# A decoder block on eight cores: B's gate columns taken out of round V and set beside attention, with longer lags and six slots used once

## The chip, the cores and the metric

The kernel runs on the 8 cores of one Trainium2 chip. Each core has TensorE (PE, with its weight loads as PEld), VectorE (DVE), ScalarE (ACT), GpSimd (POOL) and SyncE (SP), which run on their own instruction streams and meet at semaphores; 16 DMA engines bring data into a core's on-chip memory. There is no exchange between the cores: each one computes the output of its own 64 of the 512 tokens and reads all weights for it. The metric is the device time in microseconds (us) of the slowest core.

## The reference

One layer of a hybrid decoder block, on x of 512 x 2048 in float32:

```
xn   = rms_norm(x, pre_mix_g);  proj = xn @ w_in            # 2048 x 10800
oa   = hgrn2(q, f, i, g)                                    # mixer A: gated linear recurrence, 8 heads
ob   = nsa(q, kc, vc, ks, vs, kw, vw, gates)                # mixer B: compressed + selected + window attention
ya   = oa @ w_proj_a;  yb = ob @ w_proj_b
mix  = (sigmoid(merge_a) * ya + sigmoid(merge_b) * yb) @ w_out
h    = x + rms_norm(mix, post_mix_g)
out  = h + rms_norm((silu(hn @ w_gate) * (hn @ w_up)) @ w_down, post_ffn_g),  hn = rms_norm(h, pre_ffn_g)
```

merge_a and merge_b are the last 4096 columns of proj. The columns of merge_b (2048) are "B's gates": in the kernel they are four blocks of 512 columns, mb0 to mb3. They are needed only where the two mixers are merged, long after attention.

## The kernel before

All weights come to a core as one stream of 512 *units* of 128 x 1024 float32 (512 KB). `weight_stream` writes the order once, and every engine walks the same list `STREAM`; what an engine does beside a unit hangs on the unit's name and number. A unit is called by its block and its place in it: ("V", 7) is V7, ("mb1", 6) is mb1,6. There are three kinds:

- *Rounds* C, F0, F1, K, V (8 units each) are products over all 512 tokens. Their weights are split into a high and a low part: ACT writes w_hi (L1017, `split_hi`), DVE writes w_lo over the raw unit (L1360, `split_lo`), and PE makes 24 products of 512 columns per unit. The list ROUNDS says which *own blocks* (products over the core's own 64 tokens, PE reads the raw unit) stand between the units of a round, and how many units of them after each.
- *Own blocks* behind the rounds: AFTER_ROUNDS (mb2, mb3), then pb (projection of B), pa (projection of A), o (w_out), and the blocks g, u and d of the feed-forward part, to the end.
- X and I: 8 and 16 units between mb3 and pb3. For each of 16 tiles of 128 columns, `weigh_x` multiplies x by the matrix of A's attention (12 products), and `project` multiplies the result by I. An X unit serves two tiles; a pb unit stands behind each of the first twelve I.

An own block of 8 units gathers in one PSUM bank (bank 4). ACT takes it out (`take_own`, own_out, L1044), PE turns it in four small products (`turn`, "own_out, consts"), ACT takes that. The next block's first unit waits until the bank was taken.

Attention of B is 16 *steps*, one for half of a head pair. STEP_AT gives each a place in the stream: mb1,6, mb1,7, each unit of mb2 and mb3, and X0 twice. At step k PE first weighs the values of step k - VALUE_LAG, turns the probabilities of step k - TURN_LAG (L555), then makes score k in bank 6. DVE takes its maximum (negmax, L1475), ACT the exponential (probs, L1077), and DVE scales the probabilities (L1485) behind the maximum of the next step. Score k waits for the exponential of k-1, which still reads bank 6. The lags are 2 and 4.

In the first five units of round V a level of mixer A's chunk recurrence and the rotation of a head's keys go along: ACT writes decays, DVE multiplies them in (`decayed`), keeps the last level's result (`keep`, L1459, L1470), and rotates keys (L1608 to L1611). PE makes the level and the rotation at the start of the next unit. At DECAYED_AT, `past` adds 112 small products, whose results are split in four parts at PARTS_AT (att_hi, att_lo).

Where a unit lands is planned ahead, when the kernel is built, and the plan is what the change touches most. There is a ring of *slots*. A load takes the slot at the head of the ring and waits until PE is done with the unit that was there (`load`, L426 to L435; the wait at L402 is the one for direct units). The ring has 9 slots during the rounds; 16 more come when V7 is done (X_FREE), 11 more when X0 is done (HEADS_FREE), 4 when I15 is done (Y_FREE). Six of the eleven are needed by others later: `retired_by` takes them out of the ring so that their last reader lies before pa2 or o0. SP issues the loads strictly in the stream's order, so one load that waits holds all behind it.

POOL loads g_post and x_own over retired slots (L496, L498).

Of the kernel before, what the change touches and what calls it, by code (L numbers as in the profile page):

```python
# [57 lines left out]
Z_AT = 129.8125  # L58
# [9 lines left out]
)  # L68
AFTER_ROUNDS = ["mb2", "mb3"]
ROUND_NAMES = [r[0] for r in ROUNDS]  # L70

FILLERS = ["pb0", "pb1", "pb2", "pb3"]
# [1 line left out]
OWN_BANK = {b: 4 - (n + 1) % 2 for n, b in enumerate(FILLERS)}  # L74
OWN_BLOCKS = [b for r in ROUNDS for b in r[1] if b[:2] != "w1"] + AFTER_ROUNDS + FILLERS
LATE = ["pa0", "pa1", "pa2", "pa3"]
# [13 lines left out]
def weight_stream():  # L90
# [7 lines left out]
    assert not rest  # L98
    stream += [(b, q) for b in AFTER_ROUNDS for q in range(8)]
    for d in range(DT):  # L100
# [14 lines left out]
STREAM = weight_stream()  # L115
AT = {s: u for u, s in enumerate(STREAM)}
# [13 lines left out]
def turn_places():  # L130

    places = {}
    for n, b in enumerate(OWN_BLOCKS):
# [5 lines left out]
        elif after:  # L139
            places[after[0][0], after[0][1], 1] = b  # L140
        elif b == AFTER_ROUNDS[-1]:
            places["I", 0, 0] = b
# [3 lines left out]


TURN_AT = turn_places()
TURN_LAG, VALUE_LAG = 2, 4
STEPS = 2 * PAIRS  # L150

STEP_AT = {place: n for n, place in enumerate(
    [("mb1", 6), ("mb1", 7)] + [(b, q) for b in AFTER_ROUNDS for q in range(8)] + [("X", 0), ("X", 0, 1)])}

PARTS = ["cmp0", "cmp1", "q"]

SPLIT_AT = {("V", 4): ["k0"], ("V", 5): ["q", "k1"], ("V", 6): ["k2", "k3"]}

DECAYED_AT, SIGMOID_AT = ("mb1", 7), ("I", 1)
PARTS_AT = [("mb3", 1), ("mb3", 2), ("mb3", 4), ("mb3", 5)]  # L160

SPREAD_AT = [("o0", q, 0) for q in (4, 5, 6, 7)] + [("g3", q, 0) for q in (4, 5, 6, 7)]

X_FREE = ("V", 7)
HEADS_FREE, Y_FREE = ("X", 0), ("I", 15)

V_PRE, V_PREF, V_AN, V_L0, V_L1, V_B1K, V_B1V, V_N = 0, 16, 32, 40, 48, 56, 58, 60
K_ID, K_SUM, K_ROT, K_LEV, K_CM, K_C01, K_QC, K_QS, K_CC, K_SC, K_M01, K_N = (
# [3 lines left out]
def hybrid_block(nc, w, x_t, x_tok, x_own, w_gate, vecs, consts, mask, rope_k, pe, w2, b2, g_post, g_postf, out):  # L172
    with ExitStack() as ctx:
# [9 lines left out]
        slot_at = [4 * (SPLIT_RING + r) for r in range(RAW_BASE)]  # L183
        handed_back = {}
        for reader, places in ((X_FREE, [48 + 4 * r for r in range(16)]),
                               (HEADS_FREE, [Z_AT + kb for kb in (28, 32, 36, 40, 52, 56)] + [121] + [Z_AT + kb for kb in (44, 48, 68, 72)]),
                               (Y_FREE, [0, 4, 8, 112])):
            handed_back[AT[reader]] = list(range(len(slot_at), len(slot_at) + len(places)))
            slot_at += places

        retired_by = {slot_at.index(Z_AT + kb): AT[s] for kb, s in (
            (28, ("pa2", 0)), (32, ("pa2", 0)), (36, ("o0", 0)), (40, ("o0", 0)), (52, ("o0", 0)), (56, ("o0", 0)))}
        raw = [at(f"w_raw{r}", [P, UNIT], F32, kb) for r, kb in enumerate(slot_at)]

        low = [at(f"w_lo{r}", [P, UNIT], F32R, kb) for r, kb in enumerate(slot_at)]
# [181 lines left out]
        last, uses = {}, {RAW_BASE + n: loads for n, (s, loads) in enumerate(small_loads)}  # L377
        ring = list(range(RAW_BASE))


        freed_by = {r: reader for reader, slots in handed_back.items() for r in slots}
        for u in range(len(STREAM)):
            for reader in [v for v in handed_back if v <= u - len(ring)]:
                ring = handed_back.pop(reader) + ring
            r = ring.pop(0)
            if u + len(ring) < retired_by.get(r, len(STREAM)):
                ring.append(r)
            slot_of.append(r)
            before.append(last.get(r))
            uses[r] = uses.get(r, 0) + 1  # L390
            use_of.append(uses[r])
            last[r] = u
# [5 lines left out]
        def wait_unit(engine, u):  # L398

            engine.wait_ge(unit_done, u + 1)  # L400
            if DIRECT[u]:
                engine.wait_ge(even_done, DIRECT_NO[u] + 1)  # L402
# [49 lines left out]
        @block.gpsimd  # L452
        def _(pool):
            pool.dma_start(pe2[:], pe).then_inc(cmp_in, 16)
            pool.dma_start(w2s[:], w2).then_inc(cmp_in, 16)
            pool.dma_start(b2s[:], b2).then_inc(cmp_in, 16)
            def add_squares(g):
                if g <= 2:
                    pool.drain()
                    pool.tensor_tensor(XS[:, 2 * g:2 * g + 2, :], XS[:, 2 * g:2 * g + 2, :], XS[:, 2 * g:2 * g + 2, :], ALU.mult)  # L460
                    pool.drain()
                else:
                    pool.wait_ge(sq_done, g - 2)
                if not g:
                    return
                o = pool.tensor_tensor(XS[:, 0:2, :], XS[:, 0:2, :], XS[:, 2 * g:2 * g + 2, :], ALU.add)
                if g == 3:
                    o.then_inc(half_summed, 1)
                else:
                    pool.drain()  # L470


            for g in range(8):
                k = slice(2 * g, 2 * g + 2)
                pool.wait_ge(x_in[g], 16)
                if g == 0:
                    pool.wait_ge(vec_in, 16)
                gain = vec[:, V_PRE + 2 * g:V_PRE + 2 * g + 2].unsqueeze(2).to_broadcast([P, 2, OWN])
                pool.tensor_tensor(XO[:, k, :], XS[:, k, PAST:T], gain, ALU.mult).then_inc(xo_ready, 1)
                if g <= 2:  # L480
                    pool.wait_ge(x_lo, 2 * g + 2)
                    add_squares(g)
                if g == 4:
                    add_squares(3)

            pool.wait_ge(kd_ready, 8)
            for x in range(2):
                pool.dma_start(KD[x][DH:P, 0::2, 0:T], KD[x][0:DH, 0::2, 1:T + 1]).then_inc(kd_in, 16)
                pool.dma_start(KD[x][0:DH, 1::2, 1:T + 1], KD[x][DH:P, 1::2, 0:T]).then_inc(kd_in, 16)

            pool.wait_ge(unit_done, AT["w1v", 3] + 1)
            pool.dma_start(kcs[:], rope_k).then_inc(kcs_in, 16)

            gp_slots, xr_slots = list(retired_by)[0:2], list(retired_by)[2:4]
            wait_unit(pool, max(last[r] for r in gp_slots))
            pool.dma_start(GP[0:1], g_post).then_inc(gp_in, 16)  # L496
            wait_unit(pool, max(last[r] for r in xr_slots))
            pool.dma_start(XR[:], x_own).then_inc(xr_in, 16)  # L498

            pool.wait_ge(m_ready, 4)  # L500
            pool.dma_start(GPF[0:1], g_postf).then_inc(gpf_in, 16)
# [501 lines left out]
        def _(act):  # L1003
# [106 lines left out]
            def take_weighed(d):  # L1110
# [4 lines left out]
                if d < 2:  # L1115
                    wait_unit(act, AT[AFTER_ROUNDS[-1], 7])
                else:
# [41 lines left out]
            def side(name, q):  # L1159
# [84 lines left out]
                for what in SPLIT_AT.get(here, []):  # L1244
                    if what == "q":
                        round_queries()
                    else:
                        round_keys(int(what[1]))
                if here in PARTS_AT:
                    round_att(PARTS_AT.index(here))  # L1250
                if here == ("X", 0):
# [97 lines left out]
        def _(dve):  # L1349
# [145 lines left out]
            def side(name, q):  # L1495
# [148 lines left out]
                for what in SPLIT_AT.get(here, []):  # L1644
# [8 lines left out]
                    else:  # L1653
# [3 lines left out]
                        tt(KS[1][kv][0:DH], Kb[DH:P, kv, :], KS[1][kv][DH:P].bitcast(F32), SUB).then_inc(ks_ready, 1)  # L1657
                if here in PARTS_AT:
                    rest_att(PARTS_AT.index(here))
# [208 lines left out]
```

## Time and profile before

| what | us |
|---|---|
| median of 3 runs (lowest, highest) | 987.77 (987.0, 989.46) |
| the profiled execution | 986.56 |
| its span on the slowest core (5) | 984.8 |
| spans of the eight cores | 979.4 to 984.8 |
| PE busy, core 5 | 870.4 (88%) |
| DVE, ACT, POOL busy | 241.8, 207.9, 28.2 |
| read from memory | 275.03 MB, 280 GB/s over the span |

The page cuts the span into 40 slices; a digit is the busy share in tenths. A window gives busy time per engine between two times, then the clock granted to PE (1.00 is full), the mean busy share of the DMA engines and the rate in GB/s. A line of the timeline begins with the start and the duration; brackets at its end hold the idle time before it and what ended it. In a line of waits, the three numbers are the total, how many, and the longest. SPq is SP's queue, which issues loads. A busy time of PE overstates what a product costs, since products overlap: the distance between two starts is the better measure.

### The profile page before, as it was taken

The page shows a single profiled execution, that of the slowest core. Times are in us where ns is not written, and L with a number is a line of the kernel's source. Part 1 is how long each engine was busy: PE and PEld are TensorE (multiplying, and loading weights), DVE is VectorE, ACT ScalarE, POOL GpSimd, SP SyncE. Part 2 cuts the span into 40 slices and gives each one's busy share as a digit, 9 for nine tenths or more (in the row PEclk, how much of TensorE's full clock was granted, in tenths as well). Part 3 has the DMA queues.
Part 4 walks back from the last instruction along what each step waited for, and adds up shares of the span by engine and source line. Part 5 has one row for each costly group of instructions (what it writes and reads, how often), then busy time and mean ns, then how long its engine had stood idle before and what let it go on. Part 6 is the DMA issues. An engine that isn't in the chain of part 4 may idle for free.

```text
span 984.8 us, 11326 instructions; the slowest of 8 cores (979.4 to 984.8 us)
## 1 busy us (share of the span) xinstructions
PE 870.4 (88%) x4475; PEld 445.1 (45%) x4475; DVE 241.8 (25%) x415; ACT 207.9 (21%) x337; POOL 28.2 (3%) x29
## 2 busy tenths in 40 slices
PE   8999999999999999889999999887777777776775
PEld 7666875565666675556664343322121222111110
DVE  5757333324346443530012020000000000000001
ACT  3623432112232233544221221010000001000000
POOL 5400000000000000000000000000000000000000
PEclk9999999999999999999999989999999999999998
DMA  8957558888966459939979999999999999999995
GB/s 260 324 177 233 192 182 241 270 279 267 286 228 217 148 191 295 341 116 312 340 230 321 326 333 324 340 320 341 321 344 322 337 322 330 339 324 336 327 339 190
DMA packets 77572, 277.36 MB, mean 282 GB/s; under 512 B 8768, under 2 KB 8816, under 8 KB 77456
## 3 DMA queue, kind: packets, MB, share of 16 engines
q1 hardware_dynamic: 76800, 274.38, 85.2%
q0 software_dynamic: 720, 2.26, 0.9%
q8 instruction: 36, 0.59, 0.2%
q14 instruction: 16, 0.13, 0.0%
HBM read 275.03 MB, written 0.52 MB: 280 GB/s over the span
## 4 chain that ended last, share of the span: by engine, by line
PE 45%; DMA 35%; DVE 2%; ACT 1%; issue 1%; DVEq 0%; SPq 0%; ACTq 0%
PE ps L506 44%; DMA w_raw<-in_w 35%; PE ps L555 1%; DVE negmax L1475 1%; DVE probs L1485 0%; DVEq L1355 0%; SPq L435 0%; DVE y L1756 0%; ACT w_hi L1017 0%; ACT probs L1077 0%; DVE rsum L1483 0%; DVE w_lo L1360 0%; ACT junk L1152 0%; ACT own_out L1044 0%; PE ps L734 0%
## 5 line engine op out<-in xcount | busy, mean ns | idle before, releaser
L506 PE MATMUL ps<-w_raw,h_gained 128*64 128x512 f32 x704 | 182.3, 619 | 50.2 <-DMA w_raw<-in_w 49.6
L506 PE MATMUL ps<-w_raw,hidden 128*64 128x512 f32 x352 | 95.1, 616 | 39.7 <-DMA w_raw<-in_w 38.3
L1360 DVE TENSOR_TENSOR w_lo<-w_raw,w_hi 128x1024 fp32r<-128x1024 f32 x56 | 77.4, 1383 | 183.4 <-ACT w_hi L1017 183.1
L506 PEld LDWEIGHTS ps<-w_raw,h_gained 128*64 128x64 f32 x704 | 39.8, 137 | 174.6 <-DMA w_raw<-in_w 121.5
L506 PE MATMUL ps<-w_raw,own_x 128*64 128x512 f32 x448 | 107.6, 604 | 0.0
L506 PE MATMUL ps<-x_hi,w_hi 128*128 128x512 f32 x256 | 104.7, 415 | 2.9 <-ACT w_hi L1017 2.4
L506 PE MATMUL ps<-x_lo,w_hi 128*128 128x512 f32 x256 | 99.0, 391 | 0.0
L506 PE MATMUL ps<-x_hi,w_lo 128*128 128x512 f32 x256 | 98.7, 390 | 0.0
L1017 ACT ACTIVATE w_hi<-w_raw 128x1024 fp32r<-128x1024 f32 x56 | 59.2, 1057 | 152.0 <-DMA w_raw<-in_w 132.2
L506 PEld LDWEIGHTS ps<-w_raw,hidden 128*64 128x64 f32 x352 | 17.9, 134 | 115.4 <-DMA w_raw<-in_w 95.1
L506 PEld LDWEIGHTS ps<-x_hi,w_hi 128*128 128x128 f32 x256 | 48.9, 191 | 29.3 <-issue 15.9
L1713 DVE TENSOR_SCALAR up_out<-ps,rstd_h 128x512 f32<-128x512 f32 x11 | 8.3, 751 | 213.1 <-PE ps L506 213.1
L506 PEld LDWEIGHTS ps<-x_hi,w_lo 128*128 128x128 f32 x256 | 48.1, 188 | 10.6
L506 PEld LDWEIGHTS ps<-x_lo,w_hi 128*128 128x128 f32 x256 | 48.4, 189 | 8.8
L506 PEld LDWEIGHTS ps<-w_raw,own_x 128*64 128x64 f32 x448 | 27.5, 136 | 50.1 <-issue 50.1
L1314 ACT ACTIVATE own_out<-ps,rstd_h 128x512 f32<-128x512 f32 x11 | 7.6, 688 | 179.1 <-PE ps L506 179.1
L506 PEld LDWEIGHTS ps<-consts,own_out 128*128 128x128 f32 (+1 forms) x280 | 33.0, 185 | 17.7 <-issue 14.5
L506 PE MATMUL ps<-consts,own_out 128*128 128x64 f32 (+1 forms) x280 | 35.4, 270 | 0.0
L506 PE MATMUL ps<-w_raw,merged 128*64 128x512 f32 x128 | 31.3, 597 | 0.0
L1332 ACT ACTIVATE own_out<-ps 128x512 f32<-128x512 f32 x4 | 2.4, 597 | 131.8 <-PE ps L506 131.8
L1734 DVE TENSOR_TENSOR y<-ps,g_postf 64x512 f32<-64x512 f32 x4 | 2.7, 682 | 102.8 <-ACT junk L1152 102.8
L506 PE MATMUL ps<-w_hi,x_hi 128*128 128x512 f32 x64 | 27.2, 425 | 0.0
(285 smaller groups left out, 853.7 us busy)
## 6 DMA issues: line engine op xcount, KB each, us to landing
w_raw<-in_w SPq DMA_DIRECT2D x504, 512.0 KB, 18.2
x_in<-in_x_t SPq DMA_DIRECT2D x8, 512.0 KB, 13.8
w_raw<-in_x_tok SPq DMA_DIRECT2D x8, 512.0 KB, 14.1
cmp_in_k<-cmp_in_k POOLq DMA_DIRECT2D x2, 256.0 KB, 5.1
cmp_in_v<-cmp_in_v POOLq DMA_DIRECT2D x2, 256.0 KB, 7.2
rope_k<-in_rope_k POOLq DMA_DIRECT2D x1, 512.0 KB, 6.9
x_own<-in_x_own POOLq DMA_DIRECT2D x1, 512.0 KB, 6.3
out<-y SPq DMA_DIRECT2D x4, 128.0 KB, 2.3
```

The source lines that it names most:

```text
L506: return nc.tensor.matmul(o, l, r, start=start, stop=stop, skip_group_check=True)
L555: o = nc.tensor.transpose(ps[:, 5, c * P:(c + 1) * P], PB[k % 3][:, c * P:(c + 1) * P], ident)
L1017: act_fn(whi[n % SPLIT_RING][:], raw[r][:], ACT.Copy).then_inc(hi_ready, 1)
L1314: act_fn(og[j % 2][:], ps[:, 4 * (j % 2), :], ACT.Identity, scale=rh[:]).then_inc(gate_out, 1)
L1332: act_fn(ob[j % 2][:], ps[:, j % 2, :], ACT.Copy).then_inc(d_out, 1)
L1360: tt(low[r][:], raw[r][:], whi[p][:].bitcast(F32), SUB).then_inc(lo_ready, 1)
L1475: nc.vector.tensor_reduce(negmax[:, k % 4:k % 4 + 1], ps[:, 6, :], AX.X, MAX, negate=True).then_inc(max_ready, 1)
L1713: ts(ou[j % 2][:], ps[:, 4 * (j % 2) + 1, :], rh[:], None, MUL).then_inc(up_out, 1)
L1734: tt(Y[:, j * T:(j + 1) * T], ps[0:OWN, 2 + j % 2, :], GPF[:, j * T:(j + 1) * T], MUL).then_inc(d_gained, 1)
```

## The change

- Round V has no own blocks any more. AFTER_ROUNDS holds mb0 to mb3, all 32 units behind V7.
- The steps stand at every second unit of mb0, mb1 and mb3, at each unit of mb2, and once at X0: 21 places. The lags are 3 and 5. Attention's `past` moves to mb0,2 and its parts to mb1.
- The six slots that used to retire (now `passing`) are outside the ring. They become free with the others when X0 is done, but each serves one unit only: pa2,2 to pa3,3.
- Slots that are handed back join the ring as soon as the slot at its head would wait for that reader or a later one.
- POOL loads g_post when PE is done with pa2,3 and x_own when it is done with pa3,1.

The number of units, products and bytes stays.

```diff
@@ ROUNDS, AFTER_ROUNDS @@
-    ("V", ("mb0", "mb1"), (2, 2, 2, 2, 2, 2, 2, 2)),
+    ("V", (), (0, 0, 0, 0, 0, 0, 0, 0)),
 )
-AFTER_ROUNDS = ["mb2", "mb3"]
+AFTER_ROUNDS = ["mb0", "mb1", "mb2", "mb3"]
@@ lags, steps @@
-TURN_LAG, VALUE_LAG = 2, 4
+TURN_LAG, VALUE_LAG = 3, 5
 STEP_AT = {place: n for n, place in enumerate(
-    [("mb1", 6), ("mb1", 7)] + [(b, q) for b in AFTER_ROUNDS for q in range(8)] + [("X", 0), ("X", 0, 1)])}
+    [(b, q) for b in AFTER_ROUNDS for q in range(8) if q % 2 or b == "mb2"] + [("X", 0)])}
-DECAYED_AT, SIGMOID_AT = ("mb1", 7), ("I", 1)
-PARTS_AT = [("mb3", 1), ("mb3", 2), ("mb3", 4), ("mb3", 5)]
+DECAYED_AT, SIGMOID_AT = ("mb0", 2), ("I", 1)
+PARTS_AT = [("mb1", 0), ("mb1", 2), ("mb1", 4), ("mb1", 6)]
+FIRST_PASSING = ("pa2", 2)
@@ slots @@
-                               (HEADS_FREE, [Z_AT + kb for kb in (28, 32, 36, 40, 52, 56)] + [121] + [Z_AT + kb for kb in (44, 48, 68, 72)]),
+                               (HEADS_FREE, [121] + [Z_AT + kb for kb in (44, 48, 68, 72)]),
-        retired_by = {slot_at.index(Z_AT + kb): AT[s] for kb, s in (
-            (28, ("pa2", 0)), (32, ("pa2", 0)), (36, ("o0", 0)), (40, ("o0", 0)), (52, ("o0", 0)), (56, ("o0", 0)))}
+        passing = [len(slot_at) + n for n in range(6)]
+        slot_at += [Z_AT + kb for kb in (28, 32, 36, 40, 52, 56)]
@@ the plan @@
+        freed_by.update({r: AT[HEADS_FREE] for r in passing})
         for u in range(len(STREAM)):
-            for reader in [v for v in handed_back if v <= u - len(ring)]:
+            for reader in [v for v in handed_back if v <= last.get(ring[0], -1)]:
                 ring = handed_back.pop(reader) + ring
-            r = ring.pop(0)
-            if u + len(ring) < retired_by.get(r, len(STREAM)):
+            if 0 <= u - AT[FIRST_PASSING] < len(passing):
+                r = passing[u - AT[FIRST_PASSING]]
+            else:
+                r = ring.pop(0)
                 ring.append(r)
@@ gpsimd @@
-            wait_unit(pool, max(last[r] for r in gp_slots))
+            wait_unit(pool, AT[FIRST_PASSING] + 1)
             pool.dma_start(GP[0:1], g_post).then_inc(gp_in, 16)
-            wait_unit(pool, max(last[r] for r in xr_slots))
+            wait_unit(pool, AT[FIRST_PASSING] + 3)
```

On PE, at the start of attention, right behind V7, this stood in a row before (own_x: own units; q_a, k_rest: `past`; mask, keys: a score; probs: the turning of probabilities):

```order
L506 MATMUL ps<-mask_bf,ident_bf 128x512
L506 MATMUL ps<-keys_hi_over_lo_220,q_hi_first 128x512
L506 MATMUL ps<-keys_hi_over_lo_220,q_lo 128x512
L506 MATMUL ps<-w_raw_49,own_x 64x512 x2
L555 MATMUL ps<-consts,probs_230 128x128 x4
L506 MATMUL ps<-mask_bf,ident_bf 128x512
L506 MATMUL ps<-keys_lo_over_hi_224,q_hi_first 128x512
L506 MATMUL ps<-keys_lo_over_hi_224,q_lo 128x512
L506 MATMUL ps<-w_raw_50,own_x 64x512 x2
```

and this stands there now:

```order
L510 MATMUL ps<-mask_bf,ident_bf 128x512
L510 MATMUL ps<-keys_hi_over_lo_220,q_hi_first 128x512
L510 MATMUL ps<-keys_hi_over_lo_220,q_lo 128x512
L510 MATMUL ps<-w_raw_56,own_x 64x512 x2
L510 MATMUL ps<-w_raw_57,own_x 64x512 x2
L559 MATMUL ps<-consts,probs_229 128x128 x4
L510 MATMUL ps<-mask_bf,ident_bf 128x512
L510 MATMUL ps<-keys_lo_over_hi_224,q_hi_first 128x512
L510 MATMUL ps<-keys_lo_over_hi_224,q_lo 128x512
L510 MATMUL ps<-w_raw_49,own_x 64x512 x2
L510 MATMUL ps<-w_raw_58,own_x 64x512 x2
```

Score 2 and score 3 are shown in both. Two own units stand between them instead of one, and score 3 is preceded by the probabilities of step 0 (probs_229) instead of step 1 (probs_230).

On SP, the loads of o0,2 to o0,6 were before (w_raw and a slot's number; the slots count from 49 on, so w_raw_67 is slot 18 and w_raw_80 slot 31):

```order
L435 DMA w_raw_65<-in_w 128x1024 [waits even_half_done,unit_done]
L435 DMA w_raw_66<-in_w 128x1024 [waits even_half_done,unit_done]
L435 DMA w_raw_67<-in_w 128x1024 [waits even_half_done,unit_done]
L435 DMA w_raw_80<-in_w 128x1024 [waits even_half_done,unit_done]
L435 DMA w_raw_81<-in_w 128x1024 [waits even_half_done,unit_done]
```

and now pa2,1 to o0,1 are:

```order
L440 DMA w_raw_52<-in_w 128x1024 [waits even_half_done,unit_done]
L440 DMA w_raw_83<-in_w 128x1024 [waits unit_done]
L440 DMA w_raw_84<-in_w 128x1024 [waits unit_done]
L440 DMA w_raw_85<-in_w 128x1024 [waits unit_done]
L440 DMA w_raw_86<-in_w 128x1024 [waits unit_done]
L440 DMA w_raw_87<-in_w 128x1024 [waits unit_done]
L440 DMA w_raw_88<-in_w 128x1024 [waits unit_done]
L440 DMA w_raw_53<-in_w 128x1024 [waits unit_done]
```

Before, the jump from w_raw_67 (o0,4, whose slot pb2,1 had) to w_raw_80 (o0,5, whose slot I12 had) is where six slots have left the ring: the wait reaches back 36 units for o0,4 and 30 for o0,5. Now the six loads of w_raw_83 to w_raw_88 wait for X0 alone, and the next one for a unit 36 back.

On ACT, in round V, before (w_hi: the split of a V unit; decay: a level of mixer A):

```order
L1069 ACTIVATE decay_q<-prefix 128x256
L1070 ACTIVATE decay_k<-suffix 128x256
L1064 ACTIVATE merge_gates_a<-ps 128x256
L1017 ACTIVATE w_hi_129<-w_raw_49 128x1024
L1069 ACTIVATE decay_q<-prefix 128x256
L1070 ACTIVATE decay_k<-suffix 128x256
```

and now:

```order
L1021 ACTIVATE w_hi_129<-w_raw_54 128x1024
L1073 ACTIVATE decay_q<-prefix 128x256
L1074 ACTIVATE decay_k<-suffix 128x256
L1068 ACTIVATE merge_gates_a<-ps 128x256
L1021 ACTIVATE w_hi_130<-w_raw_55 128x1024
L1073 ACTIVATE decay_q<-prefix 128x256
L1074 ACTIVATE decay_k<-suffix 128x256
```

The split of V2 (w_hi_129) stood behind the decays and the gates of V0; now it stands ahead of them, and V3's behind. A split waits until PE is done with the split unit three before it (K7 for V2, V0 for V3). So ACT now comes to the decays of V0 behind K7's end and to those of V1 behind V0's, one unit later than before.

## Rows read from the trace of the kernel before

**Rows 1.** The page, section 2: busy tenths in 40 slices of 24.6 us.
```profile
PE   8999999999999999889999999887777777776775
...
DMA  8957558888966459939979999999999999999995
```

**Rows 2.** The chain of waits: first long piece of a load.
```profile
608.40 21.56 DMA w_raw<-in_w
```

**Rows 3.** Windows: busy us by engine, PEclk, DMA share, GB/s.
```profile
298.10:368.20 70.10, 70.10 (x360) 48.85 (x358) 33.91 (x59) 18.68 (x31) 0.00 (x0) 1.00 0.53 190
368.20:440.40 72.20, 64.77 (x627) 38.53 (x627) 31.38 (x81) 31.76 (x64) 0.00 (x0) 1.00 0.77 256
...
500.00:520.00 20.00, 18.45 (x132) 11.84 (x130) 2.69 (x7) 4.97 (x15) 0.00 (x0) 1.00 0.69 189
520.00:600.00 80.00, 78.79 (x368) 32.52 (x366) 12.39 (x26) 16.59 (x37) 0.49 (x1) 0.96 1.01 330
```

**Rows 4.** Timeline: X5's load; I12's product; o0,5's load; then SP's waits.
```profile
440.37 0.33 SPq L435 DMA_DIRECT2D w_raw<-in_x_tok  x1
...
501.70 1.09 PE L506 MATMUL ps<-w_raw,weighed_x 128*64 128x128 f32 x16
...
502.87 29.15 SPq L435 DMA_DIRECT2D w_raw<-in_w  x23
...
SPq L402 <- PE ps L506: 39.5, 23, 14.5
```

**Rows 5.** DMA view, 490 to 540 us: 40 slices of 1.25 us.
```profile
GB/s 305 308 318 285 351 369 418 413 279 154 79 233 193 0 164 252 3 26 242 292 305 243 302 262 256 321 377 331 256 393 229 318 262 318 377 324 341 383 341 344
```

**Rows 6.** Timeline of PE: next product, a turn, two own units, four.
```profile
505.72 1.09 PE L506 MATMUL ps<-w_raw,weighed_x 128*64 128x128 f32 x16
...
513.42 1.10 PE L506 MATMUL ps<-consts,own_out 128*128 128x64 f32 x8
...
518.53 1.94 PE L506 MATMUL ps<-w_raw,oa 128*64 128x512 f32 x8 [1.55 <-DVE oa L1672]
...
521.43 3.65 PE L506 MATMUL ps<-w_raw,oa 128*64 128x512 f32 x16
```

**Rows 7.** Timeline of a V step: ACT's split, DVE's first and last work.
```profile
302.92 1.05 ACT L1017 ACTIVATE w_hi<-w_raw 128x1024 fp32r<-128x1024 f32 x1
...
304.00 1.23 DVE L1360 TENSOR_TENSOR w_lo<-w_raw,w_hi 128x1024 fp32r<-128x1024 f32 x1 [2.30 <-ACT w_hi L1017]
...
308.25 0.06 DVE L1459 MEMSET level_wait<- 128x1 f32 x1 [1.52 <-PE ps L506]
...
309.35 0.70 DVE L1608 TENSOR_TENSOR ps<-ps,rope_k 128x512 f32<-128x512 f32 x1 [0.58 <-PE ps L506]
...
310.83 0.69 DVE L1611 TENSOR_TENSOR keys<-keys,ps 128x512 f32<-128x512 f32 x1
```

**Rows 8.** The page, section 6: issues, KB each, median us to landing.
```profile
x_own<-in_x_own POOLq DMA_DIRECT2D x1, 512.0 KB, 6.3
```

**Rows 9.** PE's waits in attention: us in total, times, longest.
```profile
PE ps L555 <- DVE probs L1485: 4.7, 9, 1.6
PE ps L555 <- ACT own_out L1044: 1.2, 1, 1.2
PE ps L506 <- ACT own_out L1044: 1.2, 1, 1.2
```

**Rows 10.** Timeline of a step with its waits: max, exponential, turn.
```profile
378.50 0.69 DVE L1475 TENSOR_REDUCE negmax<-ps 128x1 f32<-128x512 f32 x1 [2.14 <-PE ps L506]
...
379.23 0.69 ACT L1077 ACTIVATE probs<-ps,negmax 128x512 f32<-128x512 f32 x1 [1.00 <-DVE negmax L1475]
...
380.21 0.63 PE L555 MATMUL ps<-consts,probs 128*128 128x128 f32 x4 [0.74 <-DVE probs L1485]
```

**Rows 11.** Core 4: the window of the hole, its slices of 1.25 us.
```profile
500.00:520.00 20.00, 18.45 (x124) 11.31 (x124) 3.45 (x8) 4.45 (x15) 0.00 (x0) 1.00 0.72 235
...
GB/s 344 341 324 259 161 85 157 223 23 282 125 3 272 148 75 288 102 357 383 416 397 383 275 223 334 338 275 275 318 275 285 292 324 334 383 357 377 328 370 334
```

More of the change, by code:

```diff
@@ L492, in _ @@
             pool.dma_start(kcs[:], rope_k).then_inc(kcs_in, 16)
-            gp_slots, xr_slots = list(retired_by)[0:2], list(retired_by)[2:4]
-            wait_unit(pool, max(last[r] for r in gp_slots))
+            wait_unit(pool, AT[FIRST_PASSING] + 1)
             pool.dma_start(GP[0:1], g_post).then_inc(gp_in, 16)
-            wait_unit(pool, max(last[r] for r in xr_slots))
+            wait_unit(pool, AT[FIRST_PASSING] + 3)
             pool.dma_start(XR[:], x_own).then_inc(xr_in, 16)
```

## The prediction

> **What bounds the kernel now.** Start with the slices of the page [rows 1]. PE is at 9 tenths of nearly every slice up to the 25th (615 us) and falls to 7 after it, while DMA has holes in the first half (3, 4, 5, 6 tenths); the last is the 7 of the 21st slice, and from the 22nd (517 us) on it stands at 9. So there are two regimes, and the chain of waits says where they meet: its first long piece of a load starts at 608 us [rows 2]; ahead of that it is PE, behind it loads of w_raw nearly without a break. The reader should not stop there. In the second regime the end is a line: the time at which loads stop having holes, plus the bytes that are left, over the rate. The windows give both [rows 3]: 330 GB/s at a DMA share of 1.00 or more from 520 us on, but 0.69 and 189 GB/s between 500 and 520. The last hole is there, 80 us before the chain names a DMA. What counts is (a) when the loads after attention may start, and (b) what is lost between that point and 520 us. Work saved on PE after that point buys nothing.
>
> (a) Loads from X5 on wait for the reader ("X", 0). SP issues X5 at 440.37 [rows 4], so PE ended X0 then; I call this time tX. Up to it PE is the bound: busy for 70.10 of the 70.10 us of round V, and 64.77 of the 72.20 us of attention [rows 3]. (b) The ring in before.py holds 36 loads after tX: X5 to o0,4 are 36 loads; o0,5 is the first to come after six slots have been retired, and waits for I12, 30 places back. SP waits 14.5 us in one piece and issues again at 502.87, where I12's product is through (501.70 plus 1.09) [rows 4]. The slices around it show the price: GB/s of 79, 0, 3 and 26 [rows 5].
>
> **The change, part by part.** All sums are in the profiled execution's own time (986.56 us, of which 984.8 are the span); the median of the three runs is 987.77, so 1.2 us more.
>
> *Round V without own units.* An own unit is 4 matmul records; four in a row take 3.65 us and two 1.94 [rows 6], so one more costs 0.86. Fourteen units (mb0 and mb1,0 to 5) and the turn of mb0 (1.10 [rows 6]) leave the round: 14 x 0.86 + 1.0 = 13 us, and V7 ends near 355 instead of 368.2. Nothing is saved: they come back after V7. On PE this is a move at zero, if the round's other work still fits. A V step shrinks from about 9.3 (70.1 us less the short last steps) to about 7.5 us. In it ACT must make w_hi (1.05), then DVE w_lo, the decays of a level, its keep and three passes over a head's keys: from 304.00 to 311.52, of which 1.52 and 0.58 are waits for PE, so 5.4 us of work [rows 7]. That is 1.1 + 5.4 = 6.5 us in a row from the step's start, since ACT's split now stands two V units ahead and waits for the V unit just ended. That is under 7.5, so I take 0; the bounds are 0 and, should a microsecond and a half a step be missing, 12.
>
> *SP in the round.* Nine slots now hold V0 to V7 and beyond early, and 136 (mb1,0) is the first load that needs V7. It is asked for at 355 and PE wants it after eight units, four scores and the past product, some 18 us later; under light traffic 512 KB land in 6.3 us [rows 8]. Hidden. From there DMA needs 48 units x 1.59 = 76 us up to pb2,1 (0.524 MB at 330 GB/s), so it is just ready when PE ends mb3, near 430: as before, 24 loads of the next stage are in when X0 ends.
>
> *Attention with a lag of 3 and 5.* PE's 7.4 us of idle time in it are, by the waits, 4.7 us for probs from DVE (nine times), 1.2 + 1.2 for own_out [rows 9], the rest small. At the old lag, turn(k-2) needs the probabilities that DVE weighs right after the maximum of step k-1, and one own unit is too short a cover: at 380.21 PE had waited 0.74 [rows 10]. At lag 3 they are a step older: this goes. What is left is that score k needs the exponential of k-1, about 1.5 us after the score's end (378.50 + 0.69, then to 379.92); two units (1.7), or one with a turn and values, cover it. The wait at block ends stays: a block's first unit needs bank 4 taken by ACT behind the exponential, 1.2 each [rows 9]. In before.py two such ends lie in attention; now three (mb0, mb1, mb2 each end on a step). Idle after: 3 x 1.2 = 3.6. Gain 7.4 - 3.6 = 3.8 us, with bounds of 0 (rival A) and 6 (two of the three block ends covered). The probabilities' parts (att_hi, att_lo) now stand in mb1, between steps two units apart; before, they delayed the last steps of mb3. So tX becomes 436.6.
>
> *Slots.* After tX the ring has 30 slots, not 36, and six passing slots serve pa2,2 to pa3,3 once without waiting for anything but X0. o0,0 then waits for X4, 36 back, and o1,7 to o2,3 for I15. PE's pace is 4.02 us for an I with its two sums (501.70 to 505.72 [rows 4, 6]), plus 0.86 for a pb unit: 4.9 us for 2.5 loads, which need 4.0. DMA gains about 0.9 us per I on PE. Tightest is the 24th load after X5, pa2,1, which waits for pb1,3: I12 ends 62.4 after tX, so I7 at 62.4 - 5 x 4.88 = 38.0 and pb1,3 at 38.9, and the load would land at 45.2; DMA's own line (6.3 [rows 8] + 24 x 1.59) says 44.5. So at most 1 us is lost, then six loads pass freely. o0,5 waits for X5 (done about 51 after tX) and stands on DMA's line at 63.5: the 14.5 us wait is gone. The loads behind I15 (71 + 6.3 = 77 against 79 on the line) are clear too. So the hole of 500 to 520 closes. Its price by bytes is (330 - 189)/330 x 20 = 8.5 us, by engine share 0.31 x 20 = 6.2 us [rows 3]; the other cores lose less by bytes (235 GB/s on core 4 [rows 11]). I take 7.5 less 1.0 for the tight place: 6.5, with bounds of 3 (half of the share's price, if the rate drops once nobody pauses) and 9. The bytes of x_own, now loaded behind pa3,1 rather than in the hole, are inside the byte count.
>
> Core 5 reads 369, 418 and 413 GB/s just before its hole [rows 5], in the slices in which core 4 falls to 85, 157 and 223 [rows 11]. The Trainium skill (HBM Reference, Specifications (TRN2)) says that the two cores of a pair share one memory domain, and that a core alone streams faster than its share; the trace agrees with its 418. By that rule what one core loses its neighbour partly gains, and the term would be the pair's mean, (8.5 + 5.8)/2 = 7.1, instead of 8.5.
>
> *POOL.* g_post now waits for pa2,3 and x_own for pa3,1. PE first uses g_post in o0,4: eight own units (7 us) and two turns (2 us) after pa2,3, while 6.3 us were enough for a bigger load [rows 8]. If it came late, PE would wait, but PE may be 9 units (14 us) later there before a slot is missed. Zero.
>
> Sum: 986.56 - 3.8 - 6.5 = 976.3, and 977.5 as a median: my forecast.
>
> **The rivals.**
> A. Attention does not get shorter: something else (splits, bank 4, ACT's queue) takes the place of the probs wait. For it: ACT has 31.76 busy us there [rows 3]. Against: 4.7 of 7.4 us name probs. Then only the slots pay: 987.8 - 6.5 = 981.3.
> B. The hole does not close: with 30 slots the loads fall behind earlier, between pa0 and pa2, and a lower rate takes the rest. For it: the tight place above. Against: slices at 0 and 3 GB/s are missing requests, not a slow memory. Then 987.8 - 3.8 = 984.0.
> C. Slower: round V becomes bound by the serial ACT-DVE chain, and PE waits at level or rotation in each step. It decides from a chain of 7.5 us on; eight steps must each lose over 1.3 us (a chain of 8.8) to eat 10.3 us. At a chain of 9.3 us, as long as a step is today, it is 8 x 1.8 = 14 us late, less 10.3: 991.5. Against: 6.5 us from the rows, and DVE's busy time in the round is 33.91 of 70.10 us [rows 3].
> D. The gain is larger: both terms at their good ends (6 and 9): 972.8. It is the low end of my own range.
>
> **How the numbers follow.** Forecast with D 0.70 (its own range 973 to 980), A 0.14, B 0.09, C 0.07. The band of no change is 984.8 to 990.7 (0.3%). A is faster; B, at 984.0, is faster in most of its width and within the band in the rest; C is half within the band, half slower. As several small steps must all hold, I move a little to each side: faster 0.86, same 0.08, slower 0.06. The range of 8 in 10 takes the forecast and A, and the near part of B: 973.5 to 983.5.
>
> **What would show it.** Round V: PE without idle time and V7's end near 355 (a wait of PE for decays, keys or w_lo there speaks for C). Attention: no waits of PE for probs, three of about 1.2 us for own_out; X5 issued near 436.5. No wait of SP over about 8 us after X5; a DMA share over 0.95 from there on, with at most a small dip near 480; and the last load 10 us earlier at an unchanged 330 GB/s. PE should be caught by DMA later than at 608, near 620. The prediction is wrong if X5 is issued at 440 or later, if a hole shows between 470 and 520, or if the rate in the tail falls below 325 GB/s once no core pauses.

## The result and the profile after

The changed kernel takes 977.69 us (median of 4 runs) against 987.86 us for the kernel before (4 runs). The ratio is 0.9893, with a 95% interval of 0.9874 to 0.9913, so 8.6 to 12.4 us are gone. The forecast was 977.5 us with a range of 973.5 to 983.5. The profiled execution took 977.29 us, and its slowest core, core 2, spans 975.5 us. In some executions the cores of one die run at a lower granted clock and take longer; the ratios leave these out and the medians do not, so go by the ratios.

Slices of the page, 24.4 us each, to lay beside [rows 1]:
```profile
PE   8999999999999999999999999997777777776774
...
DMA  8947447878765249989999999999999999999995
```
The reader is to see two things. The 7 of the 21st slice is a 9. The holes of the first half have moved: in the 14th and 15th slices (round V) DMA stands at 2 and 4 where it stood at 4 and 5, and from the 16th on it is at 8 or 9, where the 18th and the 21st stood at 3 and 7.

The windows, with the columns of [rows 3]: round V, attention, up to 500 us, the place of the old hole, and the two stretches behind it.
```profile
298.10:355.60 57.50, 57.50 (x307) 45.11 (x305) 34.32 (x60) 17.82 (x29) 0.00 (x0) 1.00 0.31 109
355.60:437.90 82.30, 78.53 (x690) 42.65 (x691) 31.55 (x81) 32.72 (x65) 0.00 (x0) 1.00 0.94 314
437.90:500.00 62.10, 62.10 (x424) 42.40 (x423) 6.13 (x5) 20.30 (x29) 0.00 (x0) 1.00 0.95 312
500.00:520.00 20.00, 18.45 (x128) 11.31 (x124) 3.33 (x8) 4.61 (x15) 0.00 (x0) 1.00 1.00 339
520.00:600.00 80.00, 78.79 (x366) 31.92 (x364) 12.35 (x27) 16.21 (x36) 1.54 (x3) 0.96 1.00 328
600.00:940.00 340.00, 262.83 (x1090) 71.36 (x1086) 13.91 (x24) 18.41 (x35) 0.00 (x0) 0.99 1.00 330
```
PE is busy for all 57.50 us of round V. In attention it idles for 82.30 - 78.53 = 3.8 us, where it idled for 7.4. Between 500 and 520 us core 2 reads 339 GB/s, where core 5 read 189 in the trace of before, at a share of 1.00 instead of 0.69. The tail's rate is what it was, 330 GB/s.

The start of round V (the first product of V0), the issue of X5, and the waits of PE and of SP (us in total, times, longest):
```profile
300.30 0.50 PE L510 MATMUL ps<-w_hi,x_hi 128*128 128x512 f32 x1
...
437.93 0.33 SPq L440 DMA_DIRECT2D w_raw<-in_x_tok  x1
...
PE ps L510 <- ACT own_out L1048: 3.7, 3, 1.3
...
SPq L407 <- PE ps L510: 42.4, 34, 3.6
```
The row of PE is its only wait between 298 and 438 us. The row of SP is for 437.9 to 530 us: its longest wait there is 3.6 us (5.8 in the row of its other wait), where it was 14.5 [rows 4].

The issue of X5 at 437.93 looks like a gain of only 2.4 us on the 440.37 of [rows 4]. Here a reader must take care. Each trace is of its own slowest core, and core 2 of this run came to round V later: V0's first product stands at 300.30, and at 298.75 in the trace of before. From V0's first product to X5's issue it is 137.6 us now and 141.6 before. That is the gain, 4.0 us. From X5's issue to the end of the span it is 537.6 us now and 544.4 before, 6.8 us less. I use these two distances in all that follows. The first is the same to 0.2 us on all eight cores of a run, and in kernels that do not differ before X5 also on different chips; e1 below is the one exception. The second differs by 2 to 5.5 us over the cores of one run, as it holds each core's rate. As a mean of the eight cores it is 543.1 us before and 536.4 now, 6.7 less.

The chain of waits (start, us), to lay beside [rows 2]:
```profile
428.13 85.67 PE ps L510 x592
...
576.38 59.99 PE ps L510 x296
636.37 20.38 DMA w_raw<-in_w
```
PE now hands over to the loads at 636 us, not 608. Up to there the chain is PE nearly without a break, and the end is still set by bytes.

### The profile page after: what moved, and what is told of

The parts are those of the page before. It is cut to its first block, busy times and chain, and to the rows that moved or that the text cites. A ratio compares the mean times of both kernels' runs of the same rounds, so it can differ in the third digit from the quotient of the medians.

```text
span 975.5 us, 11326 instructions; the slowest of 8 cores (968.5 to 975.5 us)
## 1 busy us (share of the span) xinstructions
PE 869.7 (89%) x4475; PEld 447.6 (46%) x4475; DVE 240.5 (25%) x415; ACT 207.9 (21%) x337; POOL 28.9 (3%) x29
## 4 chain that ended last, share of the span: by engine, by line
PE 51%; DMA 32%; DVE 1%; ACT 0%; issue 0%; SPq 0%; DVEq 0%; ACTq 0%
PE ps L510 50%; DMA w_raw<-in_w 32%; PE ps L559 1%; DVE y L1760 0%; ACT own_out L1048 0%; SPq L440 0%; ACT junk L1156 0%; PE ps L738 0%; DVE h L1701 0%; DVE oa L1676 0%; DVE oa L1674 0%; DVE y L1738 0%; DVE h L1732 0%; DVEq L174 0%; ACT own_out L1336 0%
## 5 line engine op out<-in xcount | busy, mean ns | idle before, releaser
L510 PE MATMUL ps<-w_raw,h_gained 128*64 128x512 f32 x704 | 179.5, 619 | 44.1 <-DMA w_raw<-in_w 43.4
L1364 DVE TENSOR_TENSOR w_lo<-w_raw,w_hi 128x1024 fp32r<-128x1024 f32 x56 | 71.9, 1286 | 199.8 <-ACT w_hi L1021 199.6
```

The source lines that it names most:

```text
L510: return nc.tensor.matmul(o, l, r, start=start, stop=stop, skip_group_check=True)
L1364: tt(low[r][:], raw[r][:], whi[p][:].bitcast(F32), SUB).then_inc(lo_ready, 1)
```

## The experiments

After the result my theory was the prediction's own account: the gain is 4 us from the lag, before X5, and 6.5 us from the slots, behind it, and the two add up. The rivals were that the gates' new places, two units to a step, shorten attention and not the lag; that the place of PE's work matters behind X5 too; and that what the prediction called the tight place is the memory's rate and no matter of slots. The kernels ran on three more occasions on three chips: e1 to e4 where the kernel before took 985.0 us, e5 to e8 where it took 985.8, and e9, e10 and the changed kernel again where it took 985.6. So each is judged by its ratio to before on the same chip and occasion. The last two columns are read from the slowest core of each profiled execution, and between chips the last one also holds the chips' own difference.

| kernel | median us | ratio to before (95%) | V0 to X5 | X5 to end |
|---|---|---|---|---|
| before | 987.86 | 1 | 141.6 | 544.4 |
| after | 977.69 | 0.9893 (0.9874 to 0.9913) | 137.6 | 537.6 |
| after, again | 984.64 | 0.9897 (0.9881 to 0.9912) | | |
| e1, gates and slots, old lags | 976.78 | 0.9915 (0.9897 to 0.9933) | 139.0 | 536.8 |
| e2, gates and lags, old slots | 980.37 | 0.9952 (0.9936 to 0.9968) | 137.7 | 538.7 |
| e3, slots alone | 978.58 | 0.9936 (0.9921 to 0.9952) | 141.6 | 536.1 |
| e9, lags alone | 981.63 | 0.9958 (0.9944 to 0.9971) | 137.6 | 542.4 |
| e4, PE 10.9 us late before X0 | 985.96 | 1.0009 (0.9999 to 1.0019) | 148.4 | 536.4 |
| e5, PE 10.9 us late behind X0 | 981.10 | 0.9955 (0.9935 to 0.9975) | 137.7 | 540.2 |
| e10, PE 4.5 us late behind X0 | 974.97 | 0.9898 (0.9883 to 0.9914) | 137.7 | 536.0 |
| e6, passing slots from pa0,2 | 973.62 | 0.9882 (0.9862 to 0.9902) | 137.6 | 534.7 |
| e7, bank waited for behind the score | 970.25 | 0.9853 (0.9834 to 0.9872) | 133.2 | 534.2 |
| e8, e6 and e7 | 970.02 | 0.9837 (0.9817 to 0.9856) | 133.0 | 534.1 |

**The changed kernel again.** It was timed once more beside e9 and e10.

> The changed kernel itself, unaltered, timed on this chip, to stand beside the edits of it on the same chip. If the ratios of different chips may be compared: 0.989 of the kernel before, as when it was first measured (0.9893), so near 975 here. With it the price of each edit is read again.

Measured: 0.9897. The two measurements of the change agree to 0.4 us.

**e1: the old lags in the new order.**
```
-TURN_LAG, VALUE_LAG = 3, 5
+TURN_LAG, VALUE_LAG = 2, 4
```


> The changed kernel with one thing undone: TURN_LAG and VALUE_LAG are 2 and 4 again; places, slots and stream stay. Theory L (the lag removed PE's wait for the probabilities, as the prediction's sum has it): the wait for probs comes back at 4 to 5 us in all, X5 is issued about 4 us later than in the changed kernel, and the time is 981 to 982. Theory P (the places did it: two own units, 1.7 us, or one unit with values already cover what probs take, so the lag hardly matters): PE waits for probs 1 to 2 us in all, at steps of mb2, and the time is 978 to 979.5.

PE's waits between 275 and 445 us (us in total, times, longest):
```profile
PE ps L510 <- ACT own_out L1048: 4.2, 3, 1.9
PE ps L559 <- DVE probs L1489: 1.4, 4, 0.5
PE ps L510 <- DVE k_decayed L1452: 1.0, 1, 1.0
```
Only 1.4 of the 4.7 us of waits for probs [rows 9] came back, and on this core, core 5, X5 is 1.4 us later behind V0 than in the changed kernel. With two units between steps, PE is covered nearly as well at the old lag. The ratio is 0.0018 to 0.0022 above that of the changed kernel (1.8 to 2.2 us, inside the intervals), so the lag is not shown to be worth the 4 us that I gave it here.

Core 5 is not all, though. The distance from V0 to X5 is 139.0 us on cores 0, 1, 5 and 7, but 140.4 on cores 2, 4 and 6 and 141.8 on core 3, with nearly the same waits. What differs is the granted clock of PE. From 380 to 400 us on core 5, then on core 3:
```profile
380.00:400.00 20.00, 17.84 (x163) 10.01 (x162) 9.73 (x25) 9.12 (x19) 0.00 (x0) 1.00 1.00 337
380.00:400.00 20.00, 18.12 (x132) 9.67 (x128) 8.86 (x23) 8.50 (x18) 0.00 (x0) 0.83 1.01 334
```
Cores 2, 4 and 6 stand at 0.91. On core 3 the clock is at the lower of its two levels (0.50, 1.2 GHz) from 392 to 395 us, shortly after PE had stood idle for 1.9 us at the end of a block. Core 5 had the same wait and kept the full clock, so what decides between the two is open. In the changed kernel and in the kernel before, all eight cores show 1.00 in this window. As a mean of the eight cores e1's distance is 139.9 us, so the lag is worth 2.3 us there, in waits and in clock, and this agrees with the times.

**e9: the lags alone, in the old order** (one step more before mb2, as the third lag needs).
```
-TURN_LAG, VALUE_LAG = 2, 4
+TURN_LAG, VALUE_LAG = 3, 5
-    [("mb1", 6), ("mb1", 7)] + ...
+    [("mb1", 5), ("mb1", 6), ("mb1", 7)] + ...
```


> The kernel before with lags of 3 and 5 and one more place for a step ahead of the others (mb1,5, still in round V); old slots, mb0 and mb1 in round V. Theory Q (the lag removes the waits for probs wherever steps stand beside one own unit): of 4.7 us of waits for probs at most 1.5 stay, X5 is issued 3 to 4 us earlier, and as the hole at 500 to 520 stays and moves along with it, the time is 3 to 4 us under the kernel before. Rival P (the places do it): waits for probs of 3 us or more stay and the gain is under 1.5 us.

PE's waits between 275 and 445 us:
```profile
PE ps L555 <- ACT own_out L1044: 1.2, 1, 1.2
PE ps L506 <- ACT own_out L1044: 1.2, 1, 1.2
PE ps L506 <- DVE ob L1639: 0.7, 1, 0.7
```
No wait for probs is left, and V0 to X5 is 137.6 us: the whole 4.0 us, with nothing of the gates moved. So the lag alone gives 4.0 us, the whole of it. The places alone give 2.6 us on core 5 and 1.7 as a mean of the eight cores (e1 against e3), and both together give 4.0. This also says what the large edit gives before X5: nothing that the two constants with one more place don't give. The places bring a third wait at a block's end (3.7 us in total instead of 2.4), which eats the rest.

**e3: the slots alone**, on the old order: beside the changed kernel, its gates, steps, parts and lags are those of before.
```
-    ("V", (), (0, 0, 0, 0, 0, 0, 0, 0)),
+    ("V", ("mb0", "mb1"), (2, 2, 2, 2, 2, 2, 2, 2)),
-AFTER_ROUNDS = ["mb0", "mb1", "mb2", "mb3"]
+AFTER_ROUNDS = ["mb2", "mb3"]
```

> The kernel before with the new plan of slots and nothing else: mb0 and mb1 in round V, old places, lags 2 and 4. Theory H: X5 is issued when it was before (440 us, within a microsecond), the hole at 500 to 520 is gone, time 980.5 to 982 (6 to 7 us under the kernel before). Rival (both parts need each other): within 2 us of the kernel before.

The windows from 440 and from 500 us, and PE's waits for probs before them:
```profile
440.00:500.00 60.00, 60.00 (x404) 40.81 (x403) 6.13 (x5) 19.55 (x27) 0.00 (x0) 1.00 0.94 306
500.00:520.00 20.00, 18.45 (x132) 12.39 (x132) 2.69 (x7) 4.97 (x15) 0.00 (x0) 1.00 1.01 340
...
PE ps L559 <- DVE probs L1489: 4.7, 9, 1.6
```
The ratio is 0.9936: 6.3 us (4.7 to 7.8), where 6.5 were forecast. The waits for probs stand as they were, and the hole is gone. It needs nothing of the rest of the change.

**e2: the old slots under the new order.** The slot plan and POOL's two waits are those of before:
```
-        passing = [len(slot_at) + n for n in range(6)]
+        retired_by = {slot_at.index(Z_AT + kb): AT[s] for kb, s in (...)}
-            if 0 <= u - AT[FIRST_PASSING] < len(passing):
-                r = passing[u - AT[FIRST_PASSING]]
+            r = ring.pop(0)
+            if u + len(ring) < retired_by.get(r, len(STREAM)):
```


> The changed kernel with the old plan of slots (six slots join the ring at X0 and retire before pa2 and o0; POOL's two loads as before) and the new stream, places and lags. Theory H (the hole is made by the retired slots alone): SP waits about 14 us for I12 at o0,5, the DMA share between 500 and 520 us falls back to 0.7, and the time is 6 to 8 us over the changed kernel, 984 to 986. Rival (the hole closed because PE came to the I units earlier and the loads were spread differently by the new stream): at most 2 us over it, 978 to 980.

SP's wait; the window of the hole; then GB/s in 40 slices of 1.25 us from 490 us, of core 5 and of its neighbour, core 4:
```profile
SPq L403 <- PE ps L507: 40.5, 25, 14.5
...
500.00:520.00 20.00, 18.45 (x134) 11.63 (x132) 2.69 (x7) 4.97 (x15) 0.00 (x0) 1.00 0.72 203
...
GB/s 400 413 419 419 406 299 79 210 170 13 131 259 30 20 13 351 115 315 292 279 279 321 305 354 292 324 302 308 302 305 374 295 301 374 397 380 354 344 311 374
...
GB/s 33 52 229 131 56 305 79 10 256 154 121 279 193 285 351 403 413 419 419 387 380 305 259 331 292 233 321 331 416 262 344 331 328 344 364 318 338 347 344 367
```
The 14.5 us wait and the hole are back, and with them 5.4 to 5.8 us of the gain are lost (0.9952 against 0.9897 and 0.9893), a little less than the 6 to 8 expected. Read the two rates together. In the first five slices core 4 stands at 33 to 229 and core 5 reads 400 to 419; in the 16th to 19th core 4 reads 403 to 419, while core 5 comes out of its own hole. In the other three pairs (0 and 1, 2 and 3, 6 and 7) it is the same: one core reads 404 to 423 in the first three slices, and the other at most 288. A part of one core's hole is the other's gain. Over all 50 us they had 281 and 278 GB/s, against 326 in the changed kernel.

The parts add up: all but the slots (e2) 4.7 and the slots alone (e3) 6.3 make 11.0 us, against 10.2 to 10.6 measured for the change, all with intervals of 1.5 to 2 us to each side. The whole of e2 is also no more than the lag alone (e9, 4.1 us) within the intervals.

**e4: PE held up before X0** by 96 small products on a free bank, ahead of mb0's first unit (10.88 us on PE). Nothing is left out of the computation here or in e5 and e10.
```
+                    if (name, q) == ("mb0", 0):
+                        keep_warm(4, 48)
```


> The changed kernel with 48 extra small products (128 x 128) on PE ahead of mb0,0, some 7 to 10 us of PE time before X0. Theory of two regimes (before X0 PE sets when the loads behind it start; the rest is a line of bytes): X5 is issued later by the whole of it, and the end is later by the same within 1 us, 985 to 988. Rival (the memory's rate catches up, or the end is set elsewhere): the end moves by less than half of what X5 moves.

```profile
354.34 10.88 PE L510 MATMUL ps<-ones 128*128 128x128 f32 x96
...
447.60 0.33 SPq L440 DMA_DIRECT2D w_raw<-in_x_tok  x1
```
V0 to X5 grows by 10.8 us, and the time by 1.0009 - 0.9893 = 0.0116, or 11.4 us, some 2 either way. Before X0 each microsecond of PE is one of the end, and the distance behind X5, 536.4 us, is that of e1 and e3 on the same chip (536.8 and 536.1).

**e5 and e10: PE held up behind X0**, ahead of pa1's first unit, by as much and then by 20 pairs of such products instead of 48, 4.5 us.
```
+                    if (name, q) == ("pa1", 0):
+                        keep_warm(1, 48)        # e10: keep_warm(1, 20)
```


> The changed kernel with the same 48 extra small products (7 to 10 us of PE time) ahead of pa1,0, behind the I units. Theory of two regimes: PE reads units there that have been in for long, and the loads are 25 places ahead of it with 34 to 40 allowed, so no load waits longer: end within 1 us of the changed kernel (977 to 979), and the chain of waits turns from PE to DMA later than 636 us. Rival (PE is still the bound up to 636, as the chain says): later by the whole 7 to 10 us, 985 to 988.

> 20 extra small products instead of 48 ahead of pa1,0: about 4.5 us of PE time (48 took 10.8 us by the issue of X5 in the run that had them ahead of attention). With 48, the loads from g0,2 on landed 5.8 us late. Theory S (the slack of the loads behind PE is about 5 us there, as the ring falls from 40 to 34 places at g0,2): no load late, within 0.7 us of the changed kernel on this chip. Rival (a share of any lateness reaches the end): 2 to 2.5 us over it.

First two windows of e5 and SP's waits from 500 to 600 us, then the same of the changed kernel:
```profile
530.00:550.00 20.00, 20.00 (x104) 8.46 (x104) 3.40 (x8) 1.79 (x3) 1.54 (x3) 1.00 0.94 286
550.00:570.00 20.00, 20.00 (x66) 5.66 (x68) 0.68 (x1) 4.33 (x9) 0.00 (x0) 0.83 0.88 266
...
SPq L407 <- PE ps L510: 65.4, 47, 11.5
```
```profile
530.00:550.00 20.00, 20.00 (x80) 6.25 (x76) 1.70 (x4) 4.16 (x7) 1.54 (x3) 0.91 1.01 321
550.00:570.00 20.00, 20.00 (x92) 7.66 (x89) 2.05 (x3) 3.33 (x9) 0.00 (x0) 1.00 1.00 336
...
SPq L407 <- PE ps L510: 37.5, 34, 6.5
```
For e5 my theory (no effect, while the slots hold) fell. Of 10.9 us about 6 reached the end (0.9955 against 0.9893 and 0.9897). X5 stands where it stood; DMA falls to shares of 0.94 and 0.88 and SP waits for PE up to 11.5 us in a piece. By the slot plan of the code these are the loads from g0,2 on: the ring's 34 slots span 40 loads as long as the six passing ones lie among them, and 34 from g0,2 on, which waits for o0,0. An estimate from the rows bears this out. By the prediction's line (6.3 us and 1.59 per load) g0,2, the 65th load behind X5, would land at 546.2 us in e5. But PE is through o0,0 only at about 545.1 there, and a load issued then lands 6.3 later, 5.2 us behind the line. In the changed kernel PE is through o0,0 at about 535.4, some 6 us before it would matter. A second theory, that PE has some 5 us of slack there and all beyond it is paid, says nothing for 4.5 us late. e10 came out at 0.9898, and after at 0.9897 on the same chip. A loss of 2 to 2.5 us, as a share of any lateness would give, is at the edge of the intervals (1.5 us each). The windows speak against it: DMA stands at 1.00 and 1.01 in e10, where e5 has 0.94 and 0.88.

**e6: the passing slots as early as they can be.**
```
-FIRST_PASSING = ("pa2", 2)
+FIRST_PASSING = ("pa0", 2)
```


> The changed kernel with FIRST_PASSING at pa0,2 instead of pa2,2: the six slots used once serve pa0,2 to pa1,3, and from pa2,0 on each load looks 36 places back instead of 30. Theory T (the prediction's tight place is real: between pa0 and pa2 the loads are held by a 30-slot ring for 1 to 2 us): X5 as in the changed kernel, landing of pa2,1 1 to 2 us earlier, time 976 to 977. Rival (DMA's rate there is the memory's, not the slots'): 977.7 within 0.5 us.

The window of the tight place in the changed kernel, on cores 0 and 3, then in e6 on the same two:
```profile
460.00:480.00 20.00, 20.00 (x136) 13.93 (x136) 2.45 (x2) 5.40 (x8) 0.00 (x0) 1.00 0.94 315
460.00:480.00 20.00, 20.00 (x134) 13.63 (x132) 2.45 (x2) 5.38 (x8) 0.00 (x0) 1.00 0.92 300
```
```profile
460.00:480.00 20.00, 20.00 (x136) 13.94 (x136) 2.45 (x2) 5.40 (x8) 0.00 (x0) 1.00 1.00 339
460.00:480.00 20.00, 20.00 (x136) 13.47 (x135) 1.91 (x3) 5.40 (x8) 0.00 (x0) 1.00 1.00 341
```
On the slowest cores alone the two kernels look nearly alike there (0.97 on core 2 of the one, 1.00 on core 3 of the other), and I first took the dip for the memory's. All eight cores say otherwise: their shares from 460 to 480 us are 0.92 to 0.98 in the changed kernel, mean 0.95, and 0.99 to 1.02 in e6, mean 1.00. So 0.05 x 20 = 1.0 us was missing requests. The time is 1.1 to 1.5 us lower (0.9882), which is inside the intervals: the traces show the dip closed, and the times alone don't show the gain.

**e7: the wait for bank 4 moved behind the score.** The steps of mb0, mb1 and mb3 stand at the even places, and a block's wait for own_out comes after the score and no longer ahead of it.
```
-    ... if q % 2 or b == "mb2"] + [("X", 0)])}
+    ... if q % 2 == 0 or b == "mb2"] + [("X", 0)])}
                 side(name, q, 0)
+                if q == 0 and name[:2] == "mb":
+                    pe_.wait_ge(own_taken, OWN_BLOCKS.index(name))
...
-                    if q == 0:
+                    if q == 0 and name[:2] != "mb":
```


> The changed kernel with two edits: steps stand at even units of mb0, mb1 and mb3 (mb0,0, mb0,2, ...) and each unit of mb2, and a gate block's first unit waits for the bank only after the step at its place has been issued. Theory B (the 3.7 us that PE waits for own_out at the three block ends are on the path to X5, and a step of 1.3 to 2.2 us covers them): no waits for own_out, X5 issued 3 to 3.7 us earlier, time 974 to 974.8. Rival (ACT's queue is full there: own_out, exponential and att_hi push each other, and the wait turns up at a score or a turn): 976.5 to 978.

From just ahead of round V to X5, on to 500 us, and X5's issue:
```profile
298.00:434.00 136.00, 135.79 (x1000) 88.87 (x996) 65.57 (x140) 50.77 (x95) 0.00 (x0) 1.00 0.69 231
434.00:500.00 66.00, 66.00 (x449) 45.16 (x448) 6.12 (x5) 21.17 (x30) 0.00 (x0) 1.00 0.99 329
...
433.75 0.33 SPq L440 DMA_DIRECT2D w_raw<-in_x_tok  x1
```
PE idles for 0.2 of 136 us and no wait of it is left. V0 to X5 is 133.2 us, 4.4 less than in the changed kernel: its 3.8 us of idle time and 0.6 more, whose source isn't shown. The ratio of 0.9853 is 0.0040 to 0.0044 below it, 3.9 to 4.3 us. The run changes two things, the places and the point of the wait, and no run has one of them alone.

**e8: e6 and e7 together**, with both edits as shown.

> Passing slots at pa0,2 and the take behind the step together. If both theories hold and add up: 972.5 to 974. If only one pays, its value; if an earlier X5 makes the slots behind it tight, less than the sum.

Measured: 970.02 us, 0.9837, or 5.5 to 5.9 us below the changed kernel. That is the sum of the two gains (5.0 to 5.8); from e7 alone the times do not tell it apart. Its shares from 460 to 480 us are 0.99 to 1.02 on the eight cores.

## Why the prediction was right, and where not

**Two regimes.** Right. e4 gives the price of PE before X0, 11.4 us for 10.8, and "Work saved on PE after that point buys nothing" fits e10, where 4.5 us more of it cost nothing. With 10.9 us more it no longer holds (e5), and no run took work off PE there.

**Round V.** Right that PE stays busy: 57.50 of 57.50 us, so the chain of ACT and DVE fits into the shorter steps and rival C had no start. From V0's first product to the last of V7 it is 55.2 us (300.30 to 355.51) against 69.3 (298.75 to 368.01), 14.1 less, where I took 13. An own unit costs a little more than 0.86. It doesn't matter, as all of it comes back behind V7.

**SP in the round.** Right that it is hidden: PE has no wait for a load up to X0, and the DMA share behind V7 is 0.94.

**The lag.** The sum was right (3.8 forecast, 4.0 measured; 3.6 us of idle time forecast, 3.8 measured, with the three waits for own_out), so rival A falls, and e9 shows that the lag alone does it. What the prediction missed is that the lag is not the only cause. e1 shows that the places would have given 1.7 of the 4.0 us without it (2.6 on the cores whose clock did not fall). The prediction named the cause of the waits, "one own unit is too short a cover", and the change mends it twice. It had no term for the granted clock, which only e1 shows falling in attention.

**Slots.** Right: e3 gives 6.3 us and e2 5.4 to 5.8, where I took 6.5, and rival B falls with its 984.0. The size of the small term in it was right too: "at most 1 us" for the tight place is 1.0 us by the eight cores and 1.1 to 1.5 by e6's times. Its working was not. It goes back from I12 to I7 by five paces of 4.88 us, but one of the five holds a turn and takes 6.06. In the trace of before, I7's product and the unit behind it are
```profile
476.20 1.09 PE L506 MATMUL ps<-w_raw,weighed_x 128*64 128x128 f32 x16
477.13 1.03 PE L506 MATMUL ps<-w_raw,ob 128*64 128x512 f32 x4
```
So I7 ends 36.9 us after tX and not 38.0, pb1,3 ends at 37.8, and pa2,1 would land at 44.1 against 44.5 on the line: with the turn the sum gives no loss. That 1.0 us was lost all the same is shown, and why the line of loads dips there is open; the term met its size by luck.

The rule that the two cores of a pair share a memory domain (the Trainium skill, HBM Reference, Specifications (TRN2)) is seen at work in e2's two rows. By it the sum was 7.1 - 1.0 = 6.1 us, by my value 6.5, by one core's bytes 7.5. The interval of e3, 4.7 to 7.8, holds all three, so these runs show the exchange but don't tell which of the sums is best. The 7.5 of the prediction was a choice between its prices and not a sum.

**POOL, and the slack behind it.** The term was zero and stayed so; x_own landed in 9.8 us instead of 6.3, and PE did not wait for it. But the reason given, that "PE may be 9 units (14 us) later there before a slot is missed", failed: e5 and e10 show about 5 us, with some 2 of uncertainty. I had counted the ring's places at o0 and not where it is shortest, at g0,2, six places less. That the error cost nothing here is luck in this sense: POOL's loads were on time.

**Where DMA catches PE.** I said near 620; it is 636. The loads behind X5 come 6.8 us earlier relative to it while PE's pace is unchanged, so the loads stay ahead for longer than I took; this reading was not tested. No term hung on it.

**The end.** 977.5 forecast, 977.69 measured. The two terms, 3.8 and 6.5, were measured as 4.0 and 5.4 to 6.3; what is over lies within the intervals. That the forecast met the median to 0.2 us is luck: the ratio alone is uncertain by 2 us to each side.

## What to carry to other kernels

Find the last hole in the transfers, and not the first transfer in the chain of waits: everything before the hole is paid on the engine, everything behind it by bytes, and by PE again once it is late enough to hold a load back (6 of 10.9 us in e5). Measure distances from an event in the same core's trace, since the slowest core changes from run to run, and read all cores before calling a dip the memory's or a distance the same everywhere (e1). Where a wait names a step's own result, two cheap constants (the lag) may give what a rewrite of the order gives; look in the new order for the waits that it adds, as at the block ends here, worth as much again.

## What the hardware showed that I had not expected

A core whose neighbour pauses reads 400 to 419 GB/s for 5 to 6 us at a time, and the exchange runs in both directions within 25 us (e2); in the changed kernel, where nobody pauses, the slowest core reads 325 to 339 from 480 us on. By this, closing one core's hole should be worth less than its bytes, since the neighbour no longer gains from it; the measured times are too wide to show that.

Waits alone did not give the price of the shorter lag in e1. On four of eight cores the granted clock fell to 0.91 or 0.83 over 20 us of attention, and X5 came 1.4 or 2.8 us later there than on the cores at 1.00 with nearly the same waits.
